# A hybrid attention layer on one core: more seven-product pairs in two weight groups, another warm-up, one store moved

**Profile.** How to read it: one execution, slowest core, us unless ns; L and a number is a source line. 1 busy time by engine, 2 the same in 40 slices (tenths; PEclk the granted TensorE clock), 3 DMA queues, 4 the chain that set the end, 5 groups by cost and what they waited for, 6 DMA issues and landing times.

```text
span 941.8 us, 13760 instructions
## 1 busy us (share of the span) xinstructions
PE 932.4 (99%) x5066; PEld 793.9 (84%) x5066; DVE 768.5 (82%) x1312; ACT 534.8 (57%) x916; POOL 25.1 (3%) x34
## 2 busy tenths in 40 slices
PE   9999999999999999999999999999999999999996
PEld 8888888888888888888888888888888888888885
DVE  6585765777756777889998899899998999988993
ACT  7663544456536565667755556465564564754552
POOL 0020000000011110000000000000000000000000
PEclk9999999999999999999999999999999999999999
DMA  8954753566567775556557557456565694674552
GB/s 330 363 182 139 257 154 131 212 221 231 184 179 224 224 224 191 190 191 212 180 181 243 179 187 249 164 205 204 195 226 179 201 370 166 222 246 136 179 179 89
DMA packets 57074, 193.52 MB, mean 205 GB/s; under 512 B 6448, under 2 KB 9392, under 8 KB 56368
## 3 DMA queue, kind: packets, MB, share of 16 engines
q1 hardware_dynamic: 54128, 188.71, 57.5%
q0 software_dynamic: 2304, 3.15, 1.9%
q10 hardware_dynamic: 576, 0.79, 0.2%
HBM read 187.38 MB, written 2.10 MB: 201 GB/s over the span
## 4 chain that ended last, share of the span: by engine, by line
PE 97%; issue 1%; DMA 1%; DVE 1%; ACT 0%; POOLq 0%; POOL 0%; DVEq 0%; SPq 0%; ACTq 0%
PE bank L1436 23%; PE bank L1446 12%; PE bank L1488 10%; PE bank L1487 10%; PE bank L1486 10%; PE bank L1412 8%; PE bank L1413 8%; PE bank L1411 8%; PE bank L1421 2%; PE bank L1373 2%; PE bank L1547 1%; PE bank L1577 1%; DMA raw<-in_w_s_dram 1%; PE bank L1570 0%; PE bank L1601 0%
## 5 line engine op out<-in xcount | busy, mean ns | idle before, releaser
L847 DVE TENSOR_TENSOR w_lo<-raw,w_hi 128x1024 fp32r<-128x1024 f32 (+2 forms) x328 | 369.1, 1154 | 45.7 <-ACT w_hi L606 44.6
L606 ACT ACTIVATE w_hi<-raw 128x1024 fp32r<-128x1024 f32 (+2 forms) x328 | 317.5, 1002 | 64.9 <-PE bank L1488 25.3
L1436 PE MATMUL bank<-hT,w_hi 128*128 128x512 f32 x976 | 236.5, 392 | 0.2 <-DVE big L948 0.2
L1436 PEld LDWEIGHTS bank<-hT,w_hi 128*128 128x128 f32 x976 | 178.4, 188 | 34.8 <-DVE big L948 0.4
L1446 PE MATMUL bank<-hT,w_lo 128*128 128x256 f32 x976 | 132.1, 284 | 0.0
L1446 PEld LDWEIGHTS bank<-hT,w_lo 128*128 128x128 f32 x976 | 126.4, 191 | 6.6 <-issue 0.9
L606 ACT ACTIVATE w_hi<-usum 128x1024 fp32r<-128x1024 f32 x64 | 68.1, 1064 | 101.2 <-DVE usum L1049 68.3
L1486 PE MATMUL bank<-w_hi,hT 128*128 128x512 f32 x288 | 112.0, 389 | 0.0
L1487 PE MATMUL bank<-w_lo,hT 128*128 128x512 f32 x288 | 112.0, 389 | 0.0
L1488 PE MATMUL bank<-w_hi,hT 128*128 128x512 f32 x288 | 112.0, 389 | 0.0
L847 DVE TENSOR_TENSOR w_lo<-usum,w_hi 128x1024 fp32r<-128x1024 f32 x64 | 78.0, 1222 | 3.6 <-ACT w_hi L606 3.6
(11 more groups left out here) (211 smaller groups left out, 1117.2 us busy)
## 6 DMA issues: line engine op xcount, KB each, us to landing
raw<-in_w_s_dram SPq DMA_DIRECT2D x314, 512.0 KB, 4.4
bias_t<-in_bias_dram SPq DMA_DIRECT2D x24, 384.0 KB, 3.2
bias_t<-chosen POOLq DMA_DIRECT2D x16, 192.0 KB, 6.8
raw<-in_w_s_dram SPq DMA_DIRECT2D x6, 456.0 KB, 7.5
merged<-in_x_dram SPq DMA_DIRECT2D x2, 1024.0 KB, 12.8
raw<-in_w_s_dram SPq DMA_DIRECT2D x8, 256.0 KB, 3.2
big<-in_x_dram SPq DMA_DIRECT2D x1, 2048.0 KB, 9.7
big<-in_x_t_dram SPq DMA_DIRECT2D x7, 256.0 KB, 6.7
```

Source lines behind the costliest of these rows:

```text
L606: nc.scalar.activation(halves(g)[0], source(g), ACT.Copy).then_inc(hi_ready, 1)
L847: nc.vector.tensor_tensor(low, source(g), high.bitcast(F32), ALU.subtract).then_inc(lo_ready, 1)
L1436: ins = mm(bank[base(c) + n][:, :], wh[:, e, n * P:(n + 1) * P], hl_t[:, n_kt * j + e, :, :], start=j == 0 and e == 0, stop=last and e == ...
```

**Timings so far.**

- time, median of 3 (lowest to highest): 943.31 us (943.26 to 943.63)
- the profiled execution: time, span: 943.62 us, 941.8 us
- TensorE (PE) busy in the span: 932.4 us, 99%
- VectorE (DVE) busy: 768.5 us, 82%
- ScalarE (ACT) busy: 534.8 us, 57%
- chain that ended last: share by PE: 97%
- the 16 DMA engines' queue of weights: 57.5%

**Task.**

```python
h = _rmsnorm(x, ln_g[l])
(qa, ka, va, za, qb, ckv, iq, ik, iw, zb, qc, kc, vc, zc, ga, gb, gc) = _split_cols(h @ w_in[l])
ckv = _rmsnorm(ckv, ckv_g[l])
ya = _mixer_a(qa, ka, va, sink[l], t5_bias) * jax.nn.silu(za)
yb = _mixer_b(qb, ckv, iq, ik, iw, w_uk[l], w_uv[l], t5_bias) * jax.nn.silu(zb)
yc = _mixer_c(qc, kc, vc, c_rel_bias[l]) * jax.nn.silu(zc)
merged = (jax.nn.sigmoid(ga) * (ya @ w_pa[l])
          + jax.nn.sigmoid(gb) * (yb @ w_pb[l])
          + jax.nn.sigmoid(gc) * (yc @ w_pc[l]))
x = x + merged @ w_o[l]
return _rmsnorm(x, final_g)
```

**Modification.** In the first gate group the order of pieces becomes that of the other gate groups (five S and six h in place of four S and eight h). The output group gets four S and eight h in place of three S and ten h, its first S now stands after one h in place of two, and the sums of row blocks are made for four in place of three pairs of 128 rows (`NS_OUT`). `add_x`, which adds x to the group's sums, is called for both row halves at one piece. The matmuls at the start that nothing reads are nine of 128 columns on `ones` (float32, written by GpSimd) in place of eight of 512 columns on zeroes that VectorE wrote. The store of the last quarter of the last rows is issued by SyncE in place of ScalarE.

```diff
-NS_OUT = 3
+NS_OUT = 4

 def group_pieces(b, u):
-    order = "hhShhShhShhhh" if b == 3 else FIRST_ORDER if (b, u) == (0, 0) else "hShShShShSh"
+    order = "hShShhShShhh" if b == 3 else "hShShShShSh"
...
-FIRST_ORDER = "hShhShhShhSh"
...
-WARM = 8
+WARM = 9
...
-                    if t == 0 or u in (0, 2):
+                    if t == 0 or u != 1:
                         sp.wait_ge(normed, 3 * t + scaled)
                         sp.wait_ge(by_act, 2 * t + by_scalar)
                         sp.dma_start(out_v[:, t, cols], x_res[:, t, cols]).then_inc(stored, 16)
...
-            sc.wait_ge(normed, 6)
-            sc.dma_start(out_v[:, 1, 3 * CH:4 * CH], x_res[:, 1, 3 * CH:4 * CH]).then_inc(stored, 16)
...
-            nc.vector.memset(h_hi[:, 0:2, :].bitcast(F32), 0.0).then_inc(warm_ready, 1)
...
-                    if g - OUT_SUMS in (20, 21):
-                        add_x(g - OUT_SUMS - 20)
+                    if (kind, b) == ("G", 3) and j == LAST_SUM[c] + 3:
+                        for t in range(NT):
+                            add_x(t)
...
-            pe.wait_ge(warm_ready, 1)
+            pe.wait_ge(zeroed, 1)
             for _ in range(WARM):
-                mm(bank[3][:, :], h_hi[:, 0, 0:P], h_hi[:, 0:2, :], start=True, stop=True)
+                mm(bank[3][:, 0:P], ones[:, :], ones[:, :], start=True, stop=True)
```

More of the change, by code:

```diff
@@ L351, in hybrid_trunk @@
         nsink_ready = sem("nsink_ready")
-        warm_ready = sem("warm_ready")
         table_in = sem("table_in")
```

**Estimate beforehand.** The prediction took TensorE to bound the kernel, busy for 99% of the span. From 943.3 us it took 1.7 us of savings and added a 2.6 us wait, giving 944.2 us, range 942.0 to 945.6.

**Effect.** About level: a run takes 0.2% more time than it did.

The changed kernel takes 944.85 us (944.45 to 946.17, 19 runs) against 943.21 us (942.84 to 944.16, 19 runs): a ratio of 1.002, 95% interval 1.0013 to 1.0027. It is slower by 1.6 us, 0.17%. That is inside the 0.2% within which the prediction expected it, but the interval excludes a time unchanged, and its upper end lies above 0.2%. Twelve of the 19 runs lie between 944.4 and 945.0 us and seven between 945.8 and 946.2 us, with a mean granted clock (the share of TensorE's full clock that it was given) of 0.996 in place of 0.998. None of the seven was traced; experiment 2 has a trace that fits them.

The account below looks back on a forecast made before the run.

Parts of the forecast that it names:

- the two large terms: Six matmuls fewer over both groups, worth 1.36 us, against a new TensorE wait of some 2.6 us in the output group.
- One block product fewer in each of the two groups: First gate group and output group: three matmuls fewer in each, at 0.227 us per matmul, 1.36 us saved.
- A wait of 2.6 us: Output group's first S: TensorE waits for VectorE to empty banks 2 and 3, 1.1 us plus an estimated 1.5 us.
- Nothing later takes the wait back: Behind the output group's first S: the wait of some 2.6 us stays in the kernel's time in full.
- 0.25 us from a sooner start and 0.1 us from the last store: Start: TensorE begins at 0.93 us, not 1.45 us, leaving 0.25 us; end: last store no longer queues on ScalarE, about 0.1 us.
- The wait may let TensorE's clock fall, 946.5 us: Behind the output group's wait: matmuls run slowly for some us, about 946.5 us; strongest way to slower, which had 0.20.

Follow-up runs that it names:

- experiment 2: The kernel before with only the output group's part of the change (order of pieces, sums for four pairs, place of `add_x`): 946.49 us, ratio 1.0034.

**Why the prediction came out right, and what it left too small.**

The kernel became slower by 1.6 us (943.21 to 944.85 us; the profiled spans 941.8 and 943.1 us) because TensorE, which sets the time, waits 2.65 us at the first seven-product quadruple of the output group, where VectorE has not yet emptied banks 2 and 3, while the block products saved give back only 1.35 us. With those banks emptied sooner and all else of the change kept, the wait was gone and the kernel took 941.81 us, 1.4 us below the kernel before. With only the output group's part it took 946.49 us, without that part 942.48 us. So the two large terms came out by their mechanism and not by luck.

- *One block product fewer in each of the two groups, six matmuls at 0.227 us, 1.36 us.* Right. Start to start, the first gate group went from 40.80 to 40.13 us, and the output group, once it did not wait, from 41.48 to 40.80 us: 1.35 us together. Counted by the length of a matmul's row, 0.39 us, it would have been 2.3 us.
- *A wait of 2.6 us: 1.1 us because the first quadruple now comes after 12 matmuls in place of 24, and 1.5 us because larger row sums push the emptying back.* Right, with 2.65 us measured. The emptying ended 5.23 us after the group's start in place of 3.79 us, 1.44 us later, of which 0.8 us are the longer sums and 0.53 us their longer low part. With 1.07 us for the earlier need (874.50 less 873.43 us of the old trace) and 0.15 us from the end of the emptying to the first matmul (875.12 to 875.27 us) that makes the wait. That the two causes add up in this way is read from the two timelines; neither was run without the other.
- *Nothing later takes the wait back.* Right: the stage behind the output group begins 1.28 us later than before (913.47 and 912.19 us), and the span ends 1.3 us later.
- *0.25 us from a sooner start and 0.1 us from the last store.* These two terms were put too large. The runs leave about 0.1 us for both together: with them and the first gate group's order, but not the output group's, the kernel gained 0.77 us, of which 0.67 us are that group's; with all of the change and the wait gone it gained 1.44 us, of which 1.35 us are the block products. The warm-up began at 0.99 us in place of 1.45 us, but the first matmul behind the opening stage came at 25.80 us in place of 25.45 us. With the same warm-up it came between 25.20 and 25.67 us in the three other kernels that have it, and with the old one at 25.36 us in the other that has that. So the opening varies by more than the term. From ScalarE's first square of the last rows to the end it took 7.22 us in place of 7.19 us.
- *The wait may let TensorE's clock fall, 946.5 us.* This was given as the way to slower, and it happens. With the output group's part alone the granted clock was 0.70 in the 4 us behind the wait, seven matmuls cost 1.46 us more, and the time was 946.49 us. That this is the 946.5 us of the prediction is chance, since this kernel lacks the first gate group's saving of 0.67 us. With the wait lengthened to 4.91 us, 13 matmuls cost 2.73 us more and the kernel took 949.12 us. In the profiled execution of the whole change it did not happen: after a wait of 2.65 us the clock stayed at 1.00. The page "TensorE: Matmul & The Clock Gate" of the Trainium skill, section "HAM oscillation — how this bites in real kernels", says of a kernel whose bursts of matmuls are parted by waits for DMA that the clock falls in the wait and the next burst starts slow. The two traces with a fall agree, with 0.43 us from matmul to matmul in place of 0.227 us, though the wait here is for VectorE; the trace of the whole change, with 1.00, does not. Whether it fell in other executions of the whole change no trace shows; the mean granted clock of the longer ones, 0.996, is that of the trace with the fall.

The sum of the prediction, 944.2 us, lies 0.65 us below the median. About 0.25 us of that are the two terms put at 0.35 us and worth about 0.1 us. About 0.17 us are the wait, 2.65 us in place of 2.6 us, and 0.12 us that the first twelve matmuls behind it lost in the trace of the whole change. The rest, 0.3 us when counted from the 943.21 us of the kernel before, stays open; it is less than the opening varies by, for the first gate group begins between 472.59 and 473.33 us in the six traces. A fall of the clock can explain only about 0.1 us of it: the median is one of the twelve runs between 944.4 and 945.0 us, and these alone have a median of 944.74 us. The other seven, 945.8 to 946.2 us, lie above the predicted range of 942.0 to 945.6 us, and 0.3 to 0.7 us below the 946.5 us given for a clock that falls.

**What to carry to other kernels.**

When a change makes the engine that sets the time reach something sooner, look up in the old trace how long before its use that thing was ready. Here it was 1.65 us (banks emptied at 874.50 us, needed at 876.15 us), and the new order took away 2.72 us. The remedy was to put the short instructions that release that engine (two of 0.68 us) ahead of the preparation that it needs only later; the kernel then took 941.81 us. Count a saving by the distance of two starts, and a wait by its length and what a slower clock behind it may cost.

**What the runs showed of the hardware.**

A wait of 2.63 us was followed by 1.46 us of loss at the lower clock in one execution, and one of 2.65 us by 0.12 us at a granted clock of 1.00 in another kernel's, so that a wait of about this length can have two prices. The clock's fall lies inside the wait and is not seen as TensorE time until the next matmul: the granted clock was 0.97 and then 0.50 in the 4 us stretches from 872 and 876 us where the emptying was put later still and the wait was 4.91 us, and the matmuls behind it, from 876.93 us on, started 0.43 us apart until about 882.6 us.
